# Holding the first u gathers of a PEER layer back until the third-last weight unit has landed

**Profiler page.** How to read it: one execution, slowest core, us unless ns; L and a number is a source line. 1 busy time by engine, 2 the same in 40 slices (tenths; PEclk the granted TensorE clock), 3 DMA queues, 4 the chain that set the end, 5 groups by cost and what they waited for, 6 DMA issues and landing times.

```text
span 769.8 us, 7784 instructions; the slowest of 8 cores (765.2 to 769.8 us)
## 1 busy us (share of the span) xinstructions
PE 603.9 (78%) x2850; PEld 307.2 (40%) x2850; DVE 331.3 (43%) x908; ACT 159.6 (21%) x423; POOL 205.1 (27%) x138
## 2 busy tenths in 40 slices
PE   4999989788899999997856666443367888998775
PEld 1544534333356654433422545342354332542221
DVE  3011010111012110012466999999999984352111
ACT  0110110103112111002211999510581000000001
POOL 3000000000000000000133558949286863343310
PEclk9899997999999999999996757655559999999999
DMA  8999999999999999999999999999999999999993
GB/s 277 338 340 341 331 332 339 347 344 324 347 341 339 345 324 340 346 341 341 324 347 342 343 329 324 344 341 341 320 341 337 344 330 333 341 340 333 332 340 128
DMA packets 37194, 254.59 MB, mean 331 GB/s; under 512 B 5630, under 2 KB 5886, under 8 KB 6523
## 3 DMA queue, kind: packets, MB, share of 16 engines
q1 hardware_dynamic: 18436, 131.86, 50.7%
q0 software_dynamic: 18576, 121.96, 46.8%
q10 hardware_dynamic: 144, 0.26, 0.2%
HBM read 265.81 MB, written 0.52 MB: 346 GB/s over the span
## 4 chain that ended last, share of the span: by engine, by line
DMA 42%; PE 32%; DVE 20%; ACT 3%; issue 1%; SPq 1%; POOL 0%; POOLq 0%; ACTq 0%; DVEq 0%
DMA w_raw<-weights 23%; DMA raw_slots<-peer_v,v_idx 12%; PE ps_g L1087 10%; DVE raw_slots L985 9%; PE ps_g L1073 8%; PE ps_g L1350 3%; DMA raw_slots<-peer_u,idx 3%; DMA hgd_slot<-peer_v,v_idx 3%; DVE z_slot L985 3%; PE ps_t L1097 2%; PE ps_x L1147 2%; PE ps_s L1127 2%; DVE ps_x L814 2%; PE ps_t L1296 1%; ACT ob L560 1%
## 5 line engine op out<-in xcount | busy, mean ns | idle before, releaser
L1087 PE MATMUL ps_g<-w_raw,op 128*64 128x512 f32 x512 | 125.6, 619 | 20.2 <-DMA w_raw<-weights 19.2
L354 POOL DMA_INDIRECT z_slot<-peer_u,idx x18 | 35.0, 1942 | 386.1 <-DVE idx L744 367.9
L985 DVE SCALAR_TENSOR_TENSOR raw_slots<-raw_slots,n 128x2048 f32<-128x2048 f32 x41 | 92.9, 2284 | 5.4 <-DMA raw_slots<-peer_u,idx 5.2
L1350 PE MATMUL ps_g<-raw_slots,foldc 128*64 128x512 f32 x320 | 77.0, 610 | 12.8 <-DMA raw_slots<-peer_v,v_idx 12.8
L354 POOL DMA_INDIRECT raw_slots<-peer_u,idx x41 | 73.7, 1799 | 24.6 <-DVE raw_slots L985 14.0
L1073 PE MATMUL ps_g<-w_raw,xg 128*128 128x512 f32 x128 | 61.6, 643 | 11.3 <-DMA w_raw<-weights 11.3
L1087 PEld LDWEIGHTS ps_g<-w_raw,op 128*64 128x64 f32 x512 | 34.3, 139 | 80.3 <-issue 53.8
L366 POOL DMA_INDIRECT raw_slots<-peer_v,v_idx x39 | 47.6, 1222 | 45.0 <-PE ps_g L1350 33.4
L1097 PEld LDWEIGHTS ps_t<-cst,ysb 128*128 128x128 f32 x304 | 37.8, 195 | 33.2 <-issue 30.8
L1087 PE MATMUL ps_g<-w_raw,hgd 128*64 128x512 f32 x128 | 34.2, 657 | 18.3 <-DMA w_raw<-weights 18.3
L1285 PE MATMUL ps_x<-use_tab,oat 128*128 128x128 f32 x128 | 25.6, 370 | 27.5 <-DVE ps_x L814 16.8
(11 more groups left out here) (250 smaller groups left out, 782.7 us busy)
## 6 DMA issues: line engine op xcount, KB each, us to landing
w_raw<-weights SPq DMA_DIRECT2D x120, 1024.0 KB, 33.4
memf<-mem_f SPq DMA_DIRECT2D x1, 2048.0 KB, 37.1
x_fm<-x_win SPq DMA_DIRECT2D x1, 1024.0 KB, 6.4
poolw<-pool_w SPq DMA_DIRECT2D x1, 1024.0 KB
keyf<-keys SPq DMA_DIRECT2D x1, 1024.0 KB, 26.9
raw_slots<-peer_u,idx POOLq DMA_INDIRECT x41, 24.3
raw_slots<-peer_v,v_idx POOLq DMA_INDIRECT x39, 23.3
z_slot<-peer_u,idx POOLq DMA_INDIRECT x18, 21.4
```

The source lines that it names most:

```text
L354: pool.indirect_dma_start(slot[n % SLOTS], None, peer_u, bass.IndirectOffsetOnAxis(ap=idx[:, i, k:k + 1], axis=0)).then_inc(rows_in[n % SL ...
L985: dve.scalar_tensor_tensor(rows, rows, 1.0, n3[:, :], ALU.mult, ALU.mult, accum_out=dots[:, i, k:k + 1]).then_inc(dot_ok, 1)
L1087: ins = pe.matmul(bank[half, :], a, w, start=j == 0 and n < 2, stop=last and n >= 2)
L1350: ins = pe.matmul(ps_g[b][s * TOK:(s + 1) * TOK, :], foldc[:, i, k], slot[m % SLOTS][:, c * COLS:(c + 1) * COLS], start=False, stop=n == T ...
```

**Timings so far.**

- time, median of 3 runs: 781.4 us (778.86, 781.4, 798.65)
- profiled execution, span of the slowest core (7): 769.8 us
- spans of the eight cores: 765.2 to 769.8 us
- busy share PE / DVE / ACT / POOL: 78% / 43% / 21% / 27%
- moved by the DMA queues: 254.59 MB, mean 331 GB/s
- of it the weights' hardware queue / GpSimd's software queue: 131.86 MB / 121.96 MB
- chain that ended last: DMA / PE / DVE: 42% / 32% / 20%

**Task.**

```python
D_MODEL, SEQ = 2048, 512
PEER_HEADS, PEER_N_KEYS, PEER_N_EXPERTS, PEER_TOPK = 8, 128, 128 * 128, 16

def peer_retrieve(n, w_query, sub_keys):
    q = (n @ w_query).reshape(T, PEER_HEADS, 2, PEER_HALF)
    s = jnp.einsum('thpc,hpkc->thpk', q, sub_keys)
    top_s, top_i = lax.top_k(s, PEER_TOPK)
    # 16 x 16 candidate pairs of each head; the best 16 sums give the expert numbers
    ...
    return idx, gates

def peer_experts(n, idx, gates, u_table, v_table):      # tables: 16384 x 2048 float32
    ue = jnp.take(u_table, ib, axis=0)                  # rows by expert number
    a = jax.nn.gelu(jnp.einsum('td,thkd->thk', xb, ue), approximate=False)
    a = a * gb
    ve = jnp.take(v_table, ib, axis=0)
    return jnp.einsum('thk,thkd->td', a, ve)

def reference(...):
    h = h + mixer(rmsnorm(h)) @ w_out
    h = h + memory_cross_attention(h, mem, ...)
    n = rmsnorm(h, g_peer)
    idx, gates = peer_retrieve(n, w_query, sub_keys)
    h = h + peer_experts(n, idx, gates, u_table, v_table)
    return rmsnorm(h, g_final)
```

**Modification.** GpSimd, before each of its first three gathers (n = 0, 1, 2), now also waits for the semaphore that counts landings in ring slot (120 - 3) % 15 = 12 to reach 16 * 8: the eighth unit of that slot is unit 117, the third-last. Before, these three went out when the first pair's expert numbers were there (the wait for `FIRST["o"]` is fulfilled long before that).

```diff
@@ -341,6 +341,7 @@
                 if n < ZSLOTS:
 
                     pool.wait_ge(unit_done, FIRST["o"])
+                    pool.wait_ge(w_landed[(N_UNITS - 3) % RAW], 16 * (N_UNITS // RAW))
                 elif n < ZSLOTS + GRAW:
 
                     pool.wait_ge(unit_done, N_UNITS - RAW + n - ZSLOTS + 1)
```

**Predicted.** The prediction took the transfer of bytes, at about 340 GB/s, to bound the kernel. It summed +10.6 us for the first dot and -10.6 us given back by dot 3 to net 0 within about 2 us: 781 us, range 775 to 788.

**Effect.** The kernel needs nearly the same time, 0.38% more.

The changed kernel took 783.9 us (median of 6 runs, 783.13 to 784.58), the kernel before 781.8 us (median of 6 runs). One of these six, a slow run of 798.65 us, is left out of the ratio; the other five have a mean of 781.0. The ratio of the two is 1.0038, 95% interval 1.0023 to 1.0053: slower by 3.0 us (0.0038 x 781). The profiled execution took 783.13 us; its slowest core (3) has a span of 781.3 us. The span of the profile before, 769.8 us, is no fair partner for it: of the 11.5 us between them, 5.5 were there before the change acts: on these two cores the first pair's expert numbers are there at 387.50 us with the change and at 381.98 us before.

The account below looks back on a forecast made before the run.

Parts of the forecast that it names:

- The step that failed: At the held first gathers: units 118 and 119 still queued, 6.1 us of work, so the DMA engines should not run dry.
- the term of the sum that I set to 0: DMA engines idle during the hold: forecast not to run dry, so the sum held no loss for it.
- 10.6 us were forecast for the first gather: GpSimd's first gather, held for unit 117, goes out at about 393 instead of 382.4, 10.6 us later.
- bytes bound the kernel, and none are added: Whole gather stream: DMA share 0.99 to 1.00 at about 340 GB/s; the change only exchanges the order of 3 to 4 MB.
- VectorE's late start is given back: VectorE's dots 0 to 3: first dot +10.6 us, given back by dot 3 near 412, 2.3 us a dot against 3.07 a gather.
- the rival that I named: VectorE's late start is not given back, slots come free 10.6 us later: 792 us, slower by 1.4%; no separate chance given.
- the weight units end earlier: Last weight unit near 402, some 8 us earlier; its products and ScalarE's work start earlier without ending the DMA's stream.

**Why the prediction missed a small slowdown.**

The forecast was 781 us, no change; measured were 783.9 us, slower by 0.38% (0.23 to 0.53%). The time lay in the range, the direction was missed.

- **Main cause.** The transfer of bytes bounds this kernel, and the hold leaves many of the 16 DMA engines without work for some us. The third-last weight unit is complete only when the slowest engine has done its part; by then other engines have finished their parts of the last unit too, and they have nothing to do until the gathers' first bytes come. On the slowest core the unit landed at 398.6 us, but from 395 to 400 us the DMA share was 0.27 and the rate 113 GB/s, and it came back only by degrees (231, 246, 297 GB/s in the next stretches of 5 us). Held against each core's own rate from 5 to 380 us, the rate from 390 to 425 us fell short by 4.2 us' worth of transfer in the mean of the cores, beside 3.0 us measured and 3.2 us between the median spans. With the hold two units longer the shortfall was 9.9 us and the kernel 8.7 us slower; with it two units shorter 1.45 us and 1.7 us; with the same wait fulfilled beforehand none, and a ratio of 0.9989. Why the shortfall is larger than the cost in the first two of these stays open.
- **The step that failed** was that units 118 and 119 "are then still in the queue, 6.1 us of work, in which GpSimd can put several gathers behind them, so the engines should not run dry". It took the 16 engines for one queue. When the third-last unit had landed, the slowest core had 0.27 MB left of these two units' 2.1 MB, 0.8 us of work for all engines and not 6.1, and what was left lay on a few of them; over the cores it was 0.11 to 0.72 MB. Transfer lost to idle engines is the term of the sum that I set to 0; the loss measured 4.2 us by the rate, 3.6 us by the engines' busy share. The Trainium skill says in "DMA: Bandwidth & Descriptors", section "Why a DMA increments its semaphore by 16 and not by 1", that a DMA's engines finish independently and that only the full count of 16 means that all data has landed. The trace agrees: from 396 to 400 us, around the landing at 398.6 us, the weights' queue kept 23.2% of the 16 engines busy.
- **The larger part of the loss came behind the landing,** since the gathers do not refill the engines at once. On the slowest core GpSimd started the first gather 0.94 us after the landing (399.56 - 398.62), and the gathers' first bytes moved 2.8 us after it; each further gather is issued some 1.2 us after the one before. In these 2.8 us the cores lost 1.8 of the 4.2 us in the mean, before the landing 0.8, and behind the first bytes 1.6. Three of the eight cores lost 0.2 us or less before the landing. I had counted none of this; the 6.1 us of work, had they been there on every engine, would have covered the 2.8 us.
- **The hold was longer than forecast:** 10.6 us were forecast for the first gather. It was issued 12.6 us after the first pair's expert numbers in the mean of the cores, and 0.5 us after them with the wait fulfilled beforehand, so 12.1 us later.
- **Right: bytes bound the kernel, and none are added.** The changed kernel moved 254.60 MB, before 254.59, at a mean of 326 against 331 GB/s in the two profiled executions.
- **Right: VectorE's late start is given back.** The fourth dot product came 30.6 us after the first pair's expert numbers, as it did with the wait fulfilled beforehand (30.6), although the first came 20.1 us after them instead of 13.3. With VectorE alone held, so that its first dot product came 23.7 us and its fourth 30.5 us after the numbers, the kernel took a ratio of 0.9999 (0.9977 to 1.0022). So the rival that I named, a late start that is never given back, is not what happened, at this length of the hold.
- **Right, and worth nothing that can be seen:** the weight units end earlier. On the slowest core the last two units' products start at 402.1 us, 14.6 us after the numbers, where before the last unit's started 28.5 us after them (410.49 - 381.98). I take it that nothing that ends the DMA's stream depends on them.
- **What is left open.** A small price of the late dot products themselves (a ratio of 1.002) is not strictly excluded by the interval, and no run as a whole had the changed order of gathers and weights without idle engines. What speaks against a share of either is that, with the hold two units shorter, the two cores that lost no transfer had spans (775.7 and 776.0 us) like those without a hold (median 776.4), that the loss at the hold is by itself larger than the whole cost, and that from 420 to 620 us the changed kernel moves as fast as the one with the wait fulfilled beforehand (334.3 and 334.0 GB/s in the mean of the cores). One stretch within it is lower, 500 to 520 us, with 321 to 330 GB/s on the cores against 335 to 342; that alone would be worth (338 - 327) / 338 x 20 = 0.65 us, and what causes it stays open.

**What to carry to other kernels.**

Before you hold a transfer back until an earlier one "has landed", ask what each DMA engine has left at that moment, not what the queue has left: the landing is that of the slowest engine, and here some engines were then at least two units further on, and on one core four. Add the time that the next stream needs to get going, here 2.8 us from the landing to its first bytes. If a kernel's end is set by the bytes, a moment at which engines have nothing queued costs time that is at best partly won back (4.2 us of shortfall, 3.0 us slower), while no price of the order of the bytes was seen beside it. So let the waiting transfer go on an event well ahead of the end of the stream, or do not hold it at all: even with the fifth-last unit as the event, the kernel was 1.7 us slower. Look for the gap in narrow windows: a few us at a share of 0.27 do not stand out in slices of 20 us.

**What the runs showed of the hardware that I had not expected.**

- The spread between DMA engines of one stream: more than two units of 1 MB on five of the eight cores, and on one core more than four. When the third-last unit landed, 0.11 to 0.72 MB of the 2.1 MB of the two units behind it were left. With the gathers held until the fifth-last unit, the worst core had a share of 0.67 in the 1.7 us before that unit's landing, and 5 us at 152 GB/s around the first gathers; the best core's lowest 5 us were 311 GB/s, a little under the 318 to 331 of the kernel that holds nothing back. Which engines lag, and why, was not looked into.
- A core's rate can rise above its usual 340 GB/s while others are dry: from 400 to 405 us cores 5 and 6 of the changed kernel moved 411 GB/s, while cores 1, 3, 4 and 7 moved 241, 231, 221 and 147. This may be why the shortfall of 4.2 us cost only 3.0; it was not tested.
- How much slack VectorE has: with its first dot product held back alone, a fourth one 30.5 us after the first pair's expert numbers cost nothing that can be seen, and one 36.5 us after them a ratio of 1.0041, with a dip of the DMA rate some 50 us later (284 GB/s on one core), when GpSimd had to wait for slots.
